# Up projection of the second block: seven block products with tokens standing, then transposes

## The diff under test

The up projection of a block becomes a 2x2 block product: two token tiles of 128, two halves of the 1024 channels, and two column halves (gate and up). Seven products of four matmuls each (tokens stand, 256 weight columns move) leave the result with tokens on the partitions. GpSimd forms three weight sums and one in place per block, VectorE four token sums once, and per block ScalarE three copies and VectorE five sums bring the result into `hid`. Eight transposes on TensorE turn it back into two banks, from which the convolution goes on as before. The transposes and the convolution of a block stand one block later in the engines' orders.

```diff
@@ -344,6 +346,7 @@
         down_sums = take(3, 4, 4, P)
         down_w_sums = take(2, 3, 1024)
         down_parts = take(2, 6, T)
+        hid = take(2, 2, 2, T)
         st2 = small[:, 64:128]
 
         def slot(i, *shape):
@@ -418,7 +421,7 @@
         w_up = ktiles(a["w_ffn_up_2"][0])
         for f in range(KF // 2):
             parts = [w_up[:, :, half * FF + f * 256:half * FF + (f + 1) * 256] for half in range(2)]
-            load(("up", f), None, (2, KD, 256), ("up_mm", (f, 1)), parts)
+            load(("up", f), None, (2, KD, 256), ("product", (("up", f), 4)), parts)
         w_dn = ktiles(a["w_ffn_down_2"][0])
         for kc in range(3):
             for n in range(2):
@@ -429,12 +432,18 @@
 
             return w[:, 0:kk, 0:256], w[:, 0:kk, 256:512], w[:, kk:2 * kk, 0:256], w[:, kk:2 * kk, 256:512]
 
+        def up_quarters(w):
+
+            return w[:, 0, 0:4, :], w[:, 1, 0:4, :], w[:, 0, 4:8, :], w[:, 1, 4:8, :]
+
         def weight_sums(key):
 
             if key[0] == "in2":
                 return [v.rearrange("p (k n) -> p k n", k=4) for v in in2_w_sums[IN2_ORDER.index(key[1]) % 2]]
+            if key[0] == "up":
+                return [down_w_sums[:, key[1] % 2, i, :].rearrange("p (k n) -> p k n", k=4) for i in range(3)]
             kk = 3 if key[2] == 2 else 4
-            return [down_w_sums[:, key[1], i, 0:256 * kk].rearrange("p (k n) -> p k n", k=kk) for i in range(3)]
+            return [down_w_sums[:, (key[1] + KF // 2) % 2, i, 0:256 * kk].rearrange("p (k n) -> p k n", k=kk) for i in range(3)]
 
         def in2_out(ct, t, half):
             cols = slice(half * 256, half * 256 + 256)
@@ -1198,30 +1207,76 @@
                         pe.wait_ge(*S.at("mT", k // 2))
                         last = mm(b, mT[:, k, t * P:(t + 1) * P], w[:, k, :], k == 0, k == KD - 1)
                     last.then_inc(*S.up("out2_mm", (n, t)))
-            bs = {}
-            for t in range(2):
-                hn_turned(1, t)
-                w = weights(pe, ("up", 0), (2, KD, 256))
-                for half in range(2):
-                    if t == 0:
-                        bs[half] = bank(pe, ("up", 0, half), [("conv", (0, half, 1))])
-                    for i in range(2):
-                        for k in range(KD):
-                            pe.wait_ge(*S.at("hnT", (1, k, t)))
-                            c = i * T + t * P
-                            last = mm(bs[half][:, c:c + P], w[:, half, k, i * P:(i + 1) * P], h2[:, k, t * P:(t + 1) * P],
-                                      t == 0 and i == 0 and k == 0, t == 1 and i == 1 and k == KD - 1, True)
-                    if t == 1:
-                        last.then_inc(*S.up("up_mm", (0, half)))
-            for f in range(1, KF // 2):
-                w = weights(pe, ("up", f), (2, KD, 256))
+            up_banks = {}
+
+            def up_first(f):
+                up_banks[f] = b = bank(pe, ("up4", f, 0), [("up_c12", f)]), bank(pe, ("up4", f, 1), [("up_c21", f)])
+                b11, _, _, _ = up_quarters(weights(pe, ("up", f), (2, KD, 256)))
+                pe.wait_ge(*S.at("hnT", (1, 3, 0)))
+                product(b[0][:, 0:T], h2[:, 0:4, 0:P], b11, True, False).then_inc(*S.up("product", (("up", f), 1)))
+
+            def up_second(f):
+                b = up_banks[f]
+                _, _, b21, _ = up_quarters(weights(pe, ("up", f), (2, KD, 256)))
+                pe.wait_ge(*S.at("hnT", (1, 7, 0)))
+                pe.wait_ge(*S.at("up_u1", f))
+                if f > 1:
+                    pe.wait_ge(*S.at("up_a5", f))
+                product(b[0][:, 0:T], h2[:, 4:8, 0:P], b21, False, True).then_inc(*S.up("product", (("up", f), 2)))
+
+            def up_middle(f):
+                b = up_banks[f]
+                _, t3, _, _ = up_quarters(weights(pe, ("up", f), (2, KD, 256)))
+                t1, t2, _ = weight_sums(("up", f))
+                pe.wait_ge(*S.at("up_sum", 1))
+                pe.wait_ge(*S.at("w_sum", (("up", f), 1)))
+                product(b[0][:, T:2 * T], in_sums[:, 0], t1, False, False).then_inc(*S.up("product", (("up", f), 5)))
+                pe.wait_ge(*S.at("up_sum", 3))
+                pe.wait_ge(*S.at("w_sum", (("up", f), 3)))
+                product(b[1][:, 0:T], in_sums[:, 2], t3, True, False).then_inc(*S.up("product", (("up", f), 7)))
+                pe.wait_ge(*S.at("up_sum", 2))
+                pe.wait_ge(*S.at("w_sum", (("up", f), 2)))
+                product(b[1][:, T:2 * T], in_sums[:, 1], t2, False, True).then_inc(*S.up("product", (("up", f), 6)))
+
+            def up_last(f):
+                b = up_banks[f]
+                _, _, _, b22 = up_quarters(weights(pe, ("up", f), (2, KD, 256)))
+                _, _, t4 = weight_sums(("up", f))
+                pe.wait_ge(*S.at("up_sum", 4))
+                pe.wait_ge(*S.at("up_a5", f))
+                product(b[0][:, T:2 * T], in_sums[:, 3], b22, False, True).then_inc(*S.up("product", (("up", f), 3)))
+                pe.wait_ge(*S.at("w_sum", (("up", f), 4)))
+                pe.wait_ge(*S.at("up_u2", f))
+                product(b[1][:, 0:T], h2[:, 4:8, P:T], t4, False, True).then_inc(*S.up("product", (("up", f), 4)))
+
+            def up_turned(f):
+                pe.wait_ge(*S.at("up_c11", f))
+                pe.wait_ge(*S.at("up_c21", f))
                 for half in range(2):
                     b = bank(pe, ("up", f, half), [("conv", (f, half, 1))])
                     for i in range(2):
-                        for k in range(KD):
-                            last = mm(b[:, i * T:(i + 1) * T], w[:, half, k, i * P:(i + 1) * P], h2[:, k, :],
-                                      i == 0 and k == 0, i == 1 and k == KD - 1, True)
+                        for t in range(2):
+                            last = tr(b[:, i * T + t * P:i * T + (t + 1) * P], hid[:, f % 2, t, half, i * P:(i + 1) * P])
                     last.then_inc(*S.up("up_mm", (f, half)))
+
+            hn_turned(1, 0)
+            up_first(0)
+            hn_turned(1, 1)
+            up_second(0)
+            up_first(1)
+            up_second(1)
+            for f in range(2):
+                up_middle(f)
+                if f:
+                    up_turned(0)
+                up_last(f)
+            for f in range(2, KF // 2):
+                up_first(f)
+                up_middle(f)
+                up_turned(f - 1)
+                up_second(f)
+                up_last(f)
+            up_turned(KF // 2 - 1)
             down_banks = {}
             for kc in range(3):
                 kk, k0, first, end = 3 if kc == 2 else 4, 8 * kc, kc == 0, kc == 2
@@ -1724,10 +1779,19 @@
             for k2 in range(KD // 2):
                 act.wait_ge(*S.at("mT_mm", k2))
                 A(mT[:, 2 * k2:2 * k2 + 2, :], at_bank("mT", k2).rearrange("p (k t) -> p k t", k=2), ACT.Copy).then_inc(*S.up("mT", k2))
-            for t in range(2):
-                rms(1, t)
-                hn_scaled(1, t)
-            for f in range(KF // 2):
+            def up_part(name, f, i, o):
+                act.wait_ge(*S.at("product", (("up", f), i)))
+                if f >= 2:
+                    act.wait_ge(*S.at("up_u2", f - 2))
+                A(in2_parts[f % 2][:, o, :], at_bank("up4", f, 0)[:, o * T:(o + 1) * T], ACT.Copy).then_inc(*S.up(name, f))
+
+            def up_c11(f):
+                act.wait_ge(*S.at("product", (("up", f), 3)))
+                if f >= 2:
+                    act.wait_ge(*S.at("up_mm", (f - 2, 1)))
+                A(hid[:, f % 2, 0, 0, :], at_bank("up4", f, 0)[:, 0:T], ACT.Copy).then_inc(*S.up("up_c11", f))
+
+            def convolved(f):
                 for half in range(2):
                     for i in range(2):
                         fb = half * KF + 2 * f + i
@@ -1741,6 +1805,21 @@
                     n = (2 * f + i) % 4
                     act.wait_ge(*S.at("conv", (f, 0, i)))
                     A(cg[:, n, 0, :], cg[:, n, 0, :], ACT.Silu).then_inc(*S.up("up_silu", (f, i)))
+
+            rms(1, 0)
+            hn_scaled(1, 0)
+            rms(1, 1)
+            up_part("up_u1", 0, 1, 0)
+            hn_scaled(1, 1)
+            up_part("up_u1", 1, 1, 0)
+            for f in range(KF // 2):
+                if f > 1:
+                    up_part("up_u1", f, 5, 0)
+                up_part("up_a5", f, 5, 1)
+                if f:
+                    convolved(f - 1)
+                up_c11(f)
+            convolved(KF // 2 - 1)
             for n in range(2):
                 act.wait_ge(*S.at("product", (("down", n, 2), 2)))
                 A(down_parts[:, n, 0, :], at_bank("down", n, 0)[:, 0:T], ACT.Copy).then_inc(*S.up("down_u1", n))
@@ -2448,7 +2527,29 @@
                 dve.wait_ge(*S.at("res2", (1, t)))
                 V.tensor_copy(small[0:1, 242 + t:243 + t], small[0:1, 200:201]).then_inc(*S.up("x_rms", (1, t)))
                 rms(1, t)
-            for f in range(KF // 2):
```

(45 more changed lines are left out.)

## The computation

```python
D_FF, CONV_WIDTH_2 = 2816, 3

def conv_glu(x, w_up, conv_w, conv_b, w_down):
    hid = x @ w_up                          # (256, 1024) @ (1024, 5632)
    hid = lax.conv_general_dilated(hid, conv_w[:, None, :], window_strides=(1,),
        padding=((CONV_WIDTH_2 - 1, 0),), dimension_numbers=('NWC', 'WIO', 'NWC'),
        feature_group_count=2 * D_FF) + conv_b
    gate, up = hid[..., :D_FF], hid[..., D_FF:]
    return (jax.nn.silu(gate) * up) @ w_down

def second_block(x, ...):
    ...
    x = x + mixed @ w_out[l]
    x = x + conv_glu(rms_norm(x, norm2_g[l]), w_ffn_up[l], ffn_conv_w[l], ffn_conv_b[l], w_ffn_down[l])
```

## The kernel as it stood

| | |
|---|---|
| median of three runs | 1623.03 us |
| profiled execution, its own time | 1621.46 us |
| its span | 1619.7 us |
| PE busy | 1542.2 us (95%) |
| DVE busy | 785.3 us (48%) |
| ACT busy | 375.0 us (23%) |
| POOL busy | 290.6 us (18%) |
| mean granted TensorE clock | 0.994 |
| up projection, first to last matmul | about 1395 to 1550 us of the span |
| down projection behind it | about 1550 to 1619 us |

### One profiled run, no edit

One profiled execution on the slowest core, in us unless ns is written; L12 is line 12 of the kernel. 1 busy time (PEld: TensorE's weight loads), 2 busy tenths in 40 slices (PEclk: granted clock), 3 DMA queues, 4 the chain that ended last, 5 costly groups with the idle time before them and its releaser, 6 DMA issues.

```text
span 1619.7 us, 25135 instructions
## 1 busy us (share of the span) xinstructions
PE 1542.2 (95%) x10304; PEld 1123.6 (69%) x10304; DVE 785.3 (48%) x1623; ACT 375.0 (23%) x896; POOL 290.6 (18%) x296
## 2 busy tenths in 40 slices
PE   3999989999999989999999999999999989999999
PEld 3455556666655566777878888874788764788887
DVE  5889944454589977574880101012533322233322
ACT  2222243243312223223321000000214441311100
POOL 4013330000003313000110000002575200000264
PEclk9999999999999999999999999999999999999999
DMA  9846670230496545766772444443543123444441
GB/s 323 230 157 195 240 255 1 50 111 11 158 304 223 190 144 163 277 244 240 289 277 99 156 156 156 156 168 118 201 172 130 53 105 104 145 148 148 147 177 68
DMA packets 171193, 270.86 MB, mean 167 GB/s; under 512 B 51021, under 2 KB 84920, under 8 KB 169800
## 3 DMA queue, kind: packets, MB, share of 16 engines
q1 hardware_dynamic: 145840, 201.08, 36.6%
q0 software_dynamic: 16512, 42.49, 8.2%
q10 hardware_dynamic: 8728, 25.69, 4.2%
HBM read 226.16 MB, written 42.99 MB: 166 GB/s over the span
## 4 chain that ended last, share of the span: by engine, by line
PE 87%; DVE 5%; DMA 3%; ACT 2%; issue 2%; POOL 0%; DVEq 0%; ACTq 0%; SPq 0%; POOLq 0%
PE bank L481 83%; PE bank L484 5%; DMA memory<-in_w_mod 1%; DMA memory<-mc_scratch 1%; DMA memory<-in_mla_w_in 1%; ACT memory L1427 0%; DVE memory L2276 0%; DVE memory L2283 0%; DVE memory L2277 0%; DVE memory L2280 0%; DVE memory L2424 0%; DVE memory L2392 0%; DVE memory L2403 0%; ACT memory L1706 0%; DVE memory L2114 0%
## 5 line engine op out<-in xcount | busy, mean ns | idle before, releaser
L481 PE MATMUL bank<-memory 128*128 128x256 f32 (+10 forms) x9476 | 1454.0, 355 | 51.6 <-DMA memory<-in_w_mod 8.1
L481 PEld LDWEIGHTS bank<-memory 128*128 128x128 f32 (+4 forms) x9476 | 1030.9, 159 | 436.2 <-issue 266.7
L2589 POOL TENSOR_TENSOR memory<-memory 128x1024 f32<-128x1024 f32 (+1 forms) x16 | 36.9, 2306 | 600.6 <-DMA memory<-in_w_in 278.9
L484 PEld LDWEIGHTS bank<-memory 128*128 128x128 f32 (+1 forms) x828 | 94.3, 141 | 55.5 <-issue 29.4
L484 PE MATMUL bank<-memory 128*128 128x128 f32 (+1 forms) x828 | 109.3, 276 | 21.9 <-ACT memory L1271 9.0
L2550 POOL DMA_DIRECT2D mc_scratch<-memory x32 | 28.0, 876 | 508.0 <-DVE memory L1999 449.8
L2556 POOL DMA_DIRECT2D k_scratch<-memory x128 | 76.4, 631 | 14.0 <-ACT memory L1344 13.6
L2459 DVE SCALAR_TENSOR_TENSOR memory<-bank,memory 128x255 f32<-128x255 f32 x44 | 21.0, 478 | 98.3 <-ACT memory L1738 98.3
L2325 DVE TENSOR_SCALAR memory<-bank,memory 128x256 f32<-128x256 f32 x16 | 6.6, 476 | 112.3 <-PE bank L481 112.3
L2114 DVE TENSOR_REDUCE memory<-bank 128x1 f32<-128x512 f32 (+1 forms) x48 | 30.2, 684 | 63.6 <-PE bank L481 63.6
L2332 DVE TENSOR_TENSOR memory<-memory 128x256 f32<-128x256 f32 x16 | 6.7, 419 | 105.8 <-ACT memory L1607 105.8
(11 more groups left out here) (278 smaller groups left out, 1069.2 us busy)
## 6 DMA issues: line engine op xcount, KB each, us to landing
memory<-in_s_w_glu SPq DMA_DIRECT2D x16, 2048.0 KB, 8.9
memory<-in_w_mod SPq DMA_DIRECT2D x12, 2048.0 KB, 14.1
memory<-in_w_ffn_up SPq DMA_DIRECT2D x22, 1024.0 KB, 6.6
memory<-in_w_in SPq DMA_DIRECT2D x10, 2048.0 KB, 7.7
mc_scratch<-memory POOLq DMA_DIRECT2D x32, 512.0 KB, 4.4
mb_scratch<-memory ACTq DMA_DIRECT2D x32, 512.0 KB, 3.6
memory<-mb_scratch SPq DMA_DIRECT2D x32, 512.0 KB, 7.4
memory<-mc_scratch POOLq DMA_DIRECT2D x32, 512.0 KB, 6.5
```

Source lines behind the costliest of these rows:

```text
L481: return nc.tensor.matmul(o, l, r, start=start, stop=stop, skip_group_check=free)
L484: return nc.tensor.transpose(o, i, ident[0:n, 0:n])
L2589: nc.gpsimd.tensor_tensor(t1, b12, b11, ALU.subtract).then_inc(*S.up("w_sum", (key, 1)))
```

## Forecast, written ahead of the run

The prediction took TensorE to bound the kernel in the up projection: 9 us of its work saved, less 5 us of waits and pipeline refills, gave -4 us, so 1619 us, 8 times in 10 between 1614.5 and 1624.5.

## Timing with the edit

New time over old: 1.008, so slower.

The changed kernel took 1637.39 us, the median of four runs (1634.97 to 1638.67), against 1622.99 us of the kernel before in the runs beside it: a ratio of 1.008, 95% interval 1.0066 to 1.0095. The prediction was 1619 us, in a range of 1614.5 to 1624.5.

The account below looks back on a forecast made before the run.

Parts of the forecast that it names:

- off the path: Up projection, GpSimd: four sums of 2.35 us, 9.4 us a block, stay under TensorE's 13.1 us and cost nothing.
- should not wait: Steady blocks of the up projection: a first and a middle part (6.9 us) cover the sums and their transposes.
- 13.1 us was forecast: TensorE's work per block: 28 matmuls 12.1 us plus eight transposes 1.0 us, against 13.8 us before.
- 2 us of waiting until the second token tile is there: Start of the up projection: one product (1.7 us) stands before the second token tile, so TensorE idles some 2 us.
- Another 1 us was forecast: Second block of the up projection: TensorE idles about 1 us for the copies of its first product.
- 2 us was forecast: End of the up projection: last transposes wait for the last c21, VectorE about 6 us against 5.2 us of matmuls: 2 us idle.
- TensorE's own saving: Up projection: ten blocks at 0.7 us give 7 us, the first block 2 us; 9 us gained.
- 5 us forecast: Up projection: waits and pipeline refills take 5 us off the 9 us gained.
- the three named ones: TensorE's waits: second token tile 2 us, copies of the second block's first product 1 us, last transposes 2 us.
- The fear named for the slower side: Each block's uncovered chain costs 1.2 us, 13 us for eleven; +9 us or 1632 us; chance of slower 0.18.

## Looking back

### Why the prediction was wrong

**The main cause.** The kernel became 14.4 us slower because GpSimd's new weight sums hold up VectorE's operations between memory and memory, and some of these stand in front of c21, the last of the sums that make up a block's result, for which its transposes on TensorE wait. With the weight sums cut to slivers (8 of 256 columns) from block 2 on, blocks counted from 0, and nothing else changed, the kernel took 1619.54 us in place of 1637.39. With GpSimd's work whole, but the token sums for the down projection moved, one or two a block, behind the blocks' last sums, and GpSimd's sums for block 1 (the second one) held until the up projection's token sums were made, it took 1618.07 us.

**The step that failed.** The prediction put GpSimd's sums at 9.4 us a block under 13.1 us of TensorE and called them "off the path". Their own time is off it. What they do to VectorE isn't, and the prediction put that at nothing. A 128x512 sum took 0.69 us alone and 2.7 to 2.8 us beside them, the scaling of 128x1024 2.92 us in place of 0.75, a 128x256 sum up to 2.56 us in place of 0.42.

The Trainium skill, SBUF — State Buffer, section "Who interferes with whom", says that a VectorE instruction with two inputs in SBUF contends with a GpSimd instruction that reads SBUF, and that one with at most one SBUF input, outside the two-port modes, doesn't. The trace agrees: the 128x256 sums that read a bank and memory stayed at 0.41 us beside GpSimd's sums (those of block 1). Which part of the memory path is shared no run here tests. Of `tensor_scalar`, the scaling's operation, the same section says that it can enter a two-port mode and so contend too; here its 2.92 us beside GpSimd against 0.75 us without agrees.

**Steady blocks "should not wait".** This held for the blocks of plain work, at 12.97 us each where 13.1 us was forecast. It missed that VectorE's order also has the four token sums for the down projection behind blocks 3 and 7. Unhindered they are 2.8 us and cost nothing, as the run with the slivers shows. Held up, they kept c21 back and TensorE waited 5.2 us each time. Moving them behind c21, and nothing else, took the kernel to 1622.71 us. Block 1's transposes waited 1.6 us as well, for the same reason: ahead of its c21 VectorE had the two products that end block 0's convolution (4.4 us in place of 0.75) and one sum of 2.56 us in place of 0.42. This wait went when the weight sums were cut, and stayed when only the down projection's token sums were moved.

**The wait at the start.** Forecast were 2 us of waiting until the second token tile is there, since only one product is left to cover it. It was 3.5 us; the scaling of that tile was held up by 2.2 us. With only GpSimd's sums for block 1 held back until the token sums were made, the wait was 1.3 us and the kernel took 1633.42 us. Another 1 us was forecast for ScalarE's copies of the first product of block 1, and 0.6 us was measured. A wait of 0.9 us ahead of the very first product, for ScalarE's copies of the transposed first tile, had no term among the waits. Before the last transposes 1.0 us was lost where 2 us was forecast.

**The clock was left out.** The prediction had no term for it. After the longer waits TensorE ran at half its clock for a time. The windows view of the changed kernel, columns: stretch, its length, busy time and count of PE, PEld, DVE, ACT and POOL, granted clock, DMA share, GB/s:

```profile
1402.00:1404.00 2.00, 1.38 (x9) 1.34 (x10) 0.56 (x1) 0.69 (x3) 2.00 (x2) 0.86 0.47 147
1404.00:1406.00 2.00, 2.00 (x6) 1.59 (x5) 0.48 (x1) 1.49 (x6) 1.92 (x2) 0.50 0.00 0
1482.30:1484.25 1.95, 1.94 (x9) 1.95 (x10) 0.57 (x2) 0.82 (x2) 0.00 (x0) 0.50 0.00 0
1543.00:1546.00 3.00, 3.00 (x8) 2.37 (x8) 2.67 (x7) 1.93 (x5) 0.00 (x0) 0.50 0.00 0
```

0.50 is 1.2 GHz, 1.00 is 2.4 GHz. At the start the 8 matmuls behind the wait took 5.23 us and, without the long wait, 3.62: 1.6 us. At blocks 4 and 8 the matmuls from one set of transposes to the next took 12.71 and 14.04 us in place of 12.09 in the chain of waits, and the transposes 1.94 us each in place of 0.87: 4.7 us. The Trainium skill, TensorE: Matmul & The Clock Gate, section "What's actually happening", says the default state is the throttled one and "activity releases the throttle". The trace agrees: in the up projection the clock fell to 0.50 only with the three longest waits (3.5, 5.2 and 5.2 us), and came back under matmuls.

**The account closes.** With both edits, the moved sums and the held start of GpSimd, the up projection takes 150.8 us; as changed it takes 169.7 us, 18.9 us more; before it took 155.2 us. That is 10.4 us of waits at blocks 4 and 8, 2.2 us at the start, and 1.6 + 4.7 us of half clock: 18.9 us.

**What was right.** TensorE's own saving was forecast at 9 us. The kernel with both edits gained 155.2 - 150.8 = 4.4 us in the stage, and TensorE idled 5.4 us in it against 0.2 us before, so its own work fell by 9.6 us. That this kernel's median, 1618.07 us, lies so near the forecast of 1619 us is in part luck: its 5.4 us of waits against 5 us forecast hold 1.6 us (block 1) and 0.9 us (the first product) that no term named, while the three named ones came out at 2.9 us in place of 5. The fear named for the slower side was a chain of copies, sums and transposes behind the convolution that costs 1.2 us in each of the eleven blocks. VectorE's order behind the convolution was indeed where the time went, but not in each block and not by its own length: seven of the eleven sets of transposes ran without any wait, and GpSimd's sums caused three of the other four (1.6, 5.2 and 5.2 us), besides the longer wait at the start.

### What to carry to other kernels

Before work is given to an idle GpSimd, list what VectorE runs at the same time between memory and memory, and count each such operation, while GpSimd works, at about the length of one of GpSimd's (here 2.2 to 2.8 us), not at its own. Put those operations behind the last result that another engine waits for, one or two at a time; there more than three times the length (2.34 us in place of 0.69) cost nothing. A wait of TensorE that is long enough to drop its clock costs more than itself: 10.4 us of waits brought 4.7 us of slow matmuls.

### What the runs showed of the hardware that wasn't expected

- The hold-up goes both ways, by turns: GpSimd's 128x1024 sum, 2.35 us with VectorE idle or reading banks, took 2.65 to 2.79 us with sums of VectorE in between. Beside four of them, VectorE's three sums of 128x512 and one of 128x256 needed 10.8 us, GpSimd's four 10.9 us.
- The profile books the held time as busy. DVE busy rose by 49.5 us, though the new sums by their own length are 55 of 0.42 us and four of 0.69 us, 26 us. The eight token sums for the down projection, moved, stand at 18.6 us, where eight of 0.69 us would be 5.5 us.
- TensorE's clock stayed at 1.00 over waits of 1.3 and 1.6 us and fell behind those of 3.5 and 5.2 us. How long it stayed down differed between two waits of the same length: the matmuls behind took 12.71 us once and 14.04 us the other time.
- Eight f32 transposes between matmuls hold TensorE 0.87 us by the chain of waits, and the change between them and matmuls costs nothing that could be seen: 0.87 + 12.09 = 12.96 us, against 12.97 us for the block.
